# More matrix products on TensorE in the middle of a dense feed-forward

**Profile.** How to read it: one execution, slowest core, us unless ns; L and a number is a source line. 1 busy time by engine, 2 the same in 40 slices (tenths; PEclk the granted TensorE clock), 3 DMA queues, 4 the chain that set the end, 5 groups by cost and what they waited for, 6 DMA issues and landing times.

```text
span 1519.9 us, 29186 instructions
## 1 busy us (share of the span) xinstructions
PE 1458.8 (96%) x13063; PEld 905.8 (60%) x13063; DVE 603.5 (40%) x931; ACT 346.8 (23%) x426; POOL 218.8 (14%) x279
## 2 busy tenths in 40 slices
PE   6999999999999999999999999999899998999987
PEld 6998999999999989994323333233233332332332
DVE  5898777755556578653021210211002012102112
ACT  5543355344445453331100000000000000000001
POOL 3447379300000047200000000000000000000000
PEclk9999999999999999999999999999999999999999
DMA  9562475555554462589899999999999999999994
GB/s 268 171 219 94 128 247 176 186 192 169 185 189 146 140 215 84 190 318 421 343 397 410 424 426 426 425 426 425 424 426 425 426 426 424 426 426 426 426 424 203
DMA packets 127997, 468.07 MB, mean 308 GB/s; under 512 B 8448, under 2 KB 93440, under 8 KB 105344
## 3 DMA queue, kind: packets, MB, share of 16 engines
q1 hardware_dynamic: 124960, 464.54, 78.2%
q0 software_dynamic: 416, 1.05, 0.3%
q10 hardware_dynamic: 2496, 0.61, 0.2%
HBM read 461.98 MB, written 1.05 MB: 305 GB/s over the span
## 4 chain that ended last, share of the span: by engine, by line
PE 57%; DMA 7%; DVE 2%; ACT 1%; POOL 1%; issue 1%; DVEq 0%; SPq 0%; ACTq 0%; POOLq 0%
PE work L1195 14%; PE acc L1217 12%; PE acc L1195 12%; PE work L812 11%; DMA moe_ring<-in_moe_w_down 7%; PE ssm_y L1195 3%; PE acc L1155 2%; PE acc L1168 1%; DVE arena L1983 1%; DVE arena L1981 1%; PE acc L812 0%; POOL arena L2075 0%; PE work L839 0%; POOL arena L2163 0%; PE acc L903 0%
## 5 line engine op out<-in xcount | busy, mean ns | idle before, releaser
L812 PE MATMUL work<-xs,parts 128*128 128x256 f32 x3600 | 452.5, 286 | 10.4 <-DVE parts L1557 5.9
L812 PEld LDWEIGHTS work<-xs,parts 128*128 128x128 f32 x3600 | 441.2, 193 | 15.3 <-issue 10.9
L1217 PE MATMUL acc<-moe_ring,arena 128*32 128x512 f32 x2240 | 250.8, 607 | 26.6 <-DVE arena L1983 15.4
L1557 DVE TENSOR_TENSOR parts<-ring,parts 128x2048 fp32r<-128x2048 f32 x94 | 221.3, 2358 | 112.0 <-ACT parts L1290 111.7
L1195 PE MATMUL work<-moe_ring,arena 128*32 128x448 f32 x2560 | 264.1, 539 | 0.0
L1195 PE MATMUL acc<-moe_ring,arena 128*32 128x448 f32 x2048 | 216.6, 540 | 4.3 <-issue 2.9
L1290 ACT ACTIVATE parts<-ring 128x2048 fp32r<-128x2048 f32 x94 | 179.2, 1908 | 90.6 <-PE work L812 63.2
L1217 PEld LDWEIGHTS acc<-moe_ring,arena 128*32 128x32 f32 x2240 | 73.1, 112 | 202.9 <-issue 168.0
L1195 PEld LDWEIGHTS work<-moe_ring,arena 128*32 128x32 f32 x2560 | 83.8, 110 | 156.7 <-issue 156.0
L1195 PEld LDWEIGHTS acc<-moe_ring,arena 128*32 128x32 f32 x2048 | 64.1, 110 | 132.7 <-issue 127.9
L1990 DVE STREAM_TRANSPOSE arena<-acc 128x768 f32<-128x768 f32 x8 | 7.9, 982 | 247.9 <-PE acc L1173 247.9
(11 more groups left out here) (320 smaller groups left out, 1114.3 us busy)
## 6 DMA issues: line engine op xcount, KB each, us to landing
moe_ring<-in_moe_w_up SPq DMA_DIRECT2D x60, 1792.0 KB, 27.7
moe_ring<-in_moe_w_gate SPq DMA_DIRECT2D x51, 1792.0 KB, 25.4
moe_ring<-in_moe_w_down SPq DMA_DIRECT2D x43, 2048.0 KB, 31.6
ring<-in_w_in SPq DMA_DIRECT2D x44, 1024.0 KB, 6.6
moe_ring<-in_moe_w_gate SPq DMA_DIRECT2D x26, 896.0 KB, 10.9
moe_ring<-in_moe_w_down SPq DMA_DIRECT2D x18, 1024.0 KB, 30.2
ring<-in_dense_w_gate SPq DMA_DIRECT2D x14, 1024.0 KB, 5.0
ring<-in_dense_w_up SPq DMA_DIRECT2D x14, 1024.0 KB, 5.0
```

Of the source, the lines that this page charges most:

```text
L812: last = nc.tensor.matmul(out_ap, a, b, start=start and n == 0, stop=stop and n == len(pairs) - 1, skip_group_check=shared)
L1217: last = nc.tensor.matmul(acc[GRP * q:GRP * q + GRP, b, :], eh[:, half, D_FIRST[u] + f + kk, g * GRP:g * GRP + GRP], w[f + kk][:, col * OU ...
L1557: tt(parts[:, s % PARTS, 1, :], ring[:, n % RING, :], parts[:, s % PARTS, 0, :].bitcast(F32), ALU.subtract).then_inc(lo_ready, 1)
```

**Starting point.**

| what | value |
|---|---|
| time, median of 3 runs | 1521.81 us (1520.58 to 1522.52) |
| span of the profiled execution | 1519.9 us |
| TensorE (PE) busy | 1458.8 us (96%) |
| VectorE (DVE) busy | 603.5 us (40%) |
| ScalarE (ACT) busy | 346.8 us (23%) |
| GpSimd (POOL) busy | 218.8 us (14%) |
| transfers | 468.07 MB, mean 308 GB/s |

**Computes.**

```python
def swiglu(x, w_gate, w_up, w_down):
    return (jax.nn.silu(x @ w_gate) * (x @ w_up)) @ w_down

for i in range(DEPTH):
    xn = rms_norm(h, norm_mix[i])
    h = h + hybrid_mixer(xn, ...)
    xn = rms_norm(h, norm_ffn[i])
    h = h + (swiglu(xn, ...) if i % 2 == 0 else moe_swiglu(xn, ...))
return rms_norm(h, final_norm)
```

**Modification.** A function with four loops of products is added and called once, in chunk 3 of the dense part, between the up product and the down product of the chunk before. `x_parts` holds the tokens' float32r parts, `ones_b` and `neg_ones` are constants; `L` is 256 and `P` is 128. No semaphore is waited for or raised by them.

```diff
--- before.py
+++ after.py
@@ -819,6 +819,21 @@
                     nc.tensor.matmul(ssm_y[:, 0, 0:P], neg_ones[:, :], ident[:, :], start=True, stop=True,
                                      skip_group_check=True)
 
+            def extra_products():
+                whole = ssm_y[:, :, :].rearrange("p t n -> p (t n)")
+                still = x_parts[0][:, 2, 0:P]
+                wide = x_parts[0][:, 0:2, :].rearrange("p k n -> p (k n)")
+                for i in range(8):
+                    nc.tensor.matmul(whole, still, wide, start=True, stop=True, skip_group_check=True)
+                for i in range(6):
+                    nc.tensor.matmul(whole, still, wide, start=True, stop=True, skip_group_check=True)
+                    nc.tensor.matmul(whole[:, 0:L], still, wide[:, 0:L], start=True, stop=True, skip_group_check=True)
+                for i in range(8):
+                    nc.tensor.matmul(whole[:, 0:P], still, wide[:, 0:P], start=True, stop=True, skip_group_check=True)
+                for i in range(8):
+                    nc.tensor.matmul(whole[:, 0:L], ones_b[:, :], neg_ones[:, :].bitcast(BF16), start=True, stop=True,
+                                     skip_group_check=True)
+
             def sum_squares(l, part):
                 g = Group(("rms", l, part))
                 bank = begin(g)
@@ -1065,6 +1080,8 @@
                             last.then_inc(half_done, 1)
                         if c == 0 and q == 0:
                             sum_squares(0, 1)
+                    if c == 3:
+                        extra_products()
                     if c:
                         dense_down_product(c - 1)
                 dense_down_product(NHC - 1)
```

**Estimate beforehand.** The prediction took TensorE to set the pace at that place and for what follows. Its terms, 3.36, 0.72, 0.96 and 0.98 us, came together to 6.0 us, for a forecast of 1527.7 us, range 1525.4 to 1529.6 us.

**Effect.** The edit hardly moved the run time (+0.43%).

| | before | changed |
|---|---|---|
| median, 7 runs each | 1520.58 us (1519.23 to 1522.52) | 1527.92 us (1525.31 to 1528.80) |
| ratio | | 1.0043, 95% interval 1.0032 to 1.0055 |
| span of the profiled execution | 1519.9 us | 1523.6 us |
| TensorE busy | 1458.8 us | 1460.3 us |
| instructions | 29186 | 29258 |

The account below looks back on a forecast made before the run.

Parts of the forecast that it names:

- TensorE sets the pace in the dense part, so the products are paid in full: Chunk 3, ahead of chunk 2's down product: TensorE has no idle gap to swallow the added products, 6.0 us together.
- The start of the expert loads and their end move as TensorE does: Expert loads: they wait for buffers that TensorE and the splits free, so the stream starts and ends as much later as TensorE.
- The sum of 6.0 us: Added products in chunk 3: 3.36 us for 512 columns, 0.72 for 256, 0.96 for bfloat16, 0.98 for 128; bounds 5.3 to 7.0.
- Half a 256-column product, 60 ns: Added 128-column products in chunk 3: a possible rate of 0.06 us each; the forecast took 0.12 us instead.
- A stream of weights bound by transfers swallows over half of it: Expert weights: if first loads aren't held back, over half of 6 us vanishes, about 1522.5 us; chance of within 0.2%: 0.10.

**Why the prediction was right.**

The kernel became slower by 6.5 us (4.9 to 8.4), to 1527.92 us, where 6.0 us and 1527.7 us were forecast. The main cause is that the 36 added products occupy TensorE for 5.60 us (the down product behind them starts at 291.17 us, they start at 285.57) at a place where no wait follows that took them up. Put there three times, they took TensorE 16.94 us and the kernel 16.3 us (13.4 to 19.0) more. 56 products of constants in place of them took 6.04 us and the kernel 6.4 us (4.1 to 8.8) more. That the forecast lies within 0.3 us of the median is partly luck: it was built on 1521.81 us for the kernel before, which with more runs became 1520.58, and its sum was 0.4 us above what the products took, while the medians came out 7.3 us apart.

- "TensorE sets the pace in the dense part, so the products are paid in full": right. TensorE was busy for all 20.00 us from 300 to 320 us, in both kernels. From that down product to the end of the span it was 1232.6 us without products, 1232.4 with them, 1232.8 with three times as many and 1231.8 with constants alone.
- "The start of the expert loads and their end move as TensorE does": right. The first load of expert weights starts 3.43 us later between the two profiled executions, the first expert product 3.96 us later and the last group of down products, which waits for such a load, 3.70 us later; the down product behind the added ones was 3.89 us later. They lie below 5.60 us because the profiled execution of the kernel before had lost 1.71 us more by then, in code that both have.
- The sum of 6.0 us was 0.4 us too high, as each rate was borrowed from the nearest row of another kind. A product of 512 columns was taken at twice 120 ns and took 230; one of bfloat16 with 256 columns was taken at 120 ns and took 100 in this place (108 in a row of 56); one of 128 columns was taken at the 122 ns of a float32 instruction and took 106. Half a 256-column product, 60 ns, would have been far too low.
- "A stream of weights bound by transfers swallows over half of it": it didn't, as the stream itself starts later. But it is true of a place within that stream. The same 56 products of constants, in the sixth expert, changed the time by -0.6 us (-2.1 to 0.9): TensorE waits there for weights, and 7.27 us of idle time in its down product shrank to 3.19 us. With 168 of them the cost was 5.3 us (3.3 to 7.1) for 18.45 us of TensorE time.

What stays open: the medians of the first comparison are 7.3 us apart, 1.7 us over the products' time. The interval holds 5.6 us, and no trace has a place where more is lost; but the traced execution of the changed kernel is its fastest, 2.6 us below its median. With three times the products the kernel took 16.3 us more for 16.94 us of TensorE time, which speaks against a fixed part without excluding one of a microsecond or two (the interval reaches 19.0).

**What to carry to other kernels.**

Price added work by the engine's rows at that place, and ask which wait comes behind it: here, with none, it cost its own time (5.60 us of products made the kernel 6.5 us slower); in front of waits for transfers, 6.22 us of it cost nothing that shows, and of 18.45 us some 5 us were left. The stage that was bound by transfers did not take up the delay that came ahead of it, since its first loads started later too (by 3.43 us of the 3.89). Before two spans are compared, compare the time at which both reach the first changed instruction: here 1.7 us of difference lay ahead of it, which is why the spans differ by 3.7 us and the products take 5.6.

**What the runs showed of the hardware.**

A float32r product of 128 columns takes 106 ns from start to start, nearly as long as one of 256 columns (120 ns in the dense part), whereas 512 columns take 230 ns. Each product here has a weight load of its own, which takes 188 to 191 ns for float32r and 98 ns for bfloat16; whether it sets the 106 ns wasn't tried. The Trainium skill, in "TensorE: Matmul & The Clock Gate", section "Back-to-back issue gap", gives the gap of isolated products at the full clock as columns/2.4 ns plus about 2.5 ns, so 109 ns for 256 columns. The 56 bfloat16 products are not isolated but a row with a weight load each, and still come to it with 6.04 us/56 = 108 ns. By the same rule, 128 and 512 columns would be 56 and 216 ns; for such a row of loads and products the same section gives about 81 and 131 ns. For float32r the trace shows 106 and 230 ns, above both, and the measurement decides.

In the experts, idle time wasn't all the slack of TensorE. In the sixth one's down product the kernel before waited 7.27 us at a granted clock of 0.96 (from 1260 to 1300 us), and the changed kernel, whose clock was 1.00 there, waited 8.70 us, with weights that arrived at the same pace: 64 products that took 8.74 us in place of 7.28 had filled a wait. What lowered the clock in one execution and not in the other wasn't tried.
